# Selection masks written between block copies, scores kept in place, six buffers for squares, another order of the products in the pairs

**Profiler page.** How to read it: one execution, slowest core, us unless ns; L and a number is a source line. 1 busy time by engine, 2 the same in 40 slices (tenths; PEclk the granted TensorE clock), 3 DMA queues, 4 the chain that set the end, 5 groups by cost and what they waited for, 6 DMA issues and landing times. The chain is left out here.

```text
span 1947.3 us, 34185 instructions
## 1 busy us (share of the span) xinstructions
PE 1753.6 (90%) x14152; PEld 1418.9 (73%) x14152; DVE 1132.0 (58%) x2145; ACT 766.1 (39%) x1207; POOL 316.8 (16%) x291
## 2 busy tenths in 40 slices
PE   7978899999669967888759999999999999999896
PEld 7736676677547756877647878888888888888785
DVE  2469998876346634667634646644446654444755
ACT  3264754563245533333134433322233332223441
POOL 1101232223022210122212111000021000000422
PEclk9998899998879988999779999999999999999998
DMA  3101133453011032120054322333332333333222
GB/s 131 33 3 49 36 111 111 124 180 112 1 56 44 12 132 95 47 91 15 14 189 141 97 87 98 98 97 98 97 96 90 119 103 103 98 96 95 80 76 87
DMA packets 87434, 167.56 MB, mean 86 GB/s; under 512 B 7216, under 2 KB 47824, under 8 KB 87280
## 3 DMA queue, kind: packets, MB, share of 16 engines
q1 hardware_dynamic: 86704, 164.32, 26.3%
q10 hardware_dynamic: 576, 1.05, 0.2%
HBM read 136.51 MB, written 28.84 MB: 85 GB/s over the span
## 5 line engine op out<-in xcount | busy, mean ns | idle before, releaser
L602 PE MATMUL acc<-h_hi,w_hi 128*128 128x512 f32 x768 | 304.6, 397 | 21.9 <-DVE w_lo L670 15.9
L604 PE MATMUL acc<-h_hi,w_lo 128*128 128x512 f32 x768 | 300.9, 392 | 0.0
L603 PE MATMUL acc<-h_lo,w_hi 128*128 128x512 f32 x768 | 300.8, 392 | 0.0
L506 ACT ACTIVATE w_hi<-w_raw 128x1024 fp32r<-128x1024 f32 x160 | 168.4, 1053 | 143.5 <-DMA w_raw<-w_ffn 143.5
L670 DVE TENSOR_TENSOR w_lo<-w_raw,w_hi 128x1024 fp32r<-128x1024 f32 x160 | 206.5, 1291 | 7.5 <-ACT w_hi L506 7.5
L602 PE MATMUL acc<-ffn_hi_lo,w_hi 128*128 128x512 f32 x512 | 200.3, 391 | 1.3 <-DVE ffn_hi_lo L718 1.3
L603 PE MATMUL acc<-ffn_hi_lo,w_hi 128*128 128x512 f32 x512 | 199.2, 389 | 0.0
L604 PE MATMUL acc<-ffn_hi_lo,w_lo 128*128 128x512 f32 x512 | 199.2, 389 | 0.0
L602 PEld LDWEIGHTS acc<-h_hi,w_hi 128*128 128x128 f32 x768 | 145.3, 189 | 55.0 <-DVE w_lo L670 16.7
L237 PE MATMUL z_acc<-h_hi,w_in_hi 128*128 128x512 f32 x416 | 167.7, 403 | 8.4 <-PEq L1821 8.4
L297 POOL TENSOR_TENSOR post_squares_total<-post_squares_total,post_squares 128x512 f32<-128x512 f32 x40 | 57.0, 1425 | 694.2 <-ACT post_squares L290 692.8
(11 more groups left out here) (303 smaller groups left out, 3537.6 us busy)
## 6 DMA issues: line engine op xcount, KB each, us to landing
w_raw<-w_ffn SPq DMA_DIRECT2D x128, 512.0 KB, 3.5
w_in_raw<-w_in SPq DMA_DIRECT2D x31, 512.0 KB, 3.7
rwkv_factors<-rs_then_masks_and_values SPq DMA_DIRECT2D x28, 512.0 KB, 6.4
factors<-rwkv_factors SPq DMA_DIRECT2D x32, 448.0 KB, 6.8
w_raw<-w_out SPq DMA_DIRECT2D x16, 512.0 KB, 3.6
w_raw<-w_gate SPq DMA_DIRECT2D x16, 512.0 KB, 3.5
rs_then_masks_and_values<-xT SPq DMA_DIRECT2D x16, 256.0 KB, 7.5
x<-xT SPq DMA_DIRECT2D x16, 256.0 KB, 4.0
```

What stands on the lines that cost most here:

```text
L506: act.activation(wh[:, g % RING, :], w_raw[:, g % RING, :], ACT.Copy).then_inc(rounded, 1)
L602: pe.matmul(out, w_hi, a_hi, start=first, stop=False)
L603: pe.matmul(out, w_hi, a_lo, start=False, stop=False)
L604: return pe.matmul(out, w_lo, a_hi, start=False, stop=last)
```

**Starting point.**

| | us |
|---|---|
| median of 3 runs | 1954.29 |
| profiled execution, its own time | 1948.95 |
| its span | 1947.3 |
| TensorE busy in the span | 1753.6 (90%) |
| VectorE busy | 1132.0 (58%) |
| ScalarE busy | 766.1 (39%) |
| TensorE busy in 500 to 525 us / 525 to 550 us (of 25) | 16.93 / 3.78 |
| VectorE busy in 225 to 250 / 275 to 300 us (of 25) | 24.32 / 24.62 |
| from one block copy to the next, starts (469.77 and 480.65 us) | 10.88 |
| VectorE's reciprocal of a pair, 128x1024 | 6.55 |

**Reference program.**

```python
h = rms_norm(x, norm_mix_pre[i])
z = h @ w_in[i]                                    # one joint projection
z_rwkv, z_dsa = z[..., :RWKV_COLS], z[..., RWKV_COLS:]
y_rwkv = rwkv7_time_mix(z_rwkv, ...)               # token shift, decays, 8 heads of 64
y_dsa = dsa_attention(z_dsa, ...)                  # scores of an index, top 256 keys, softmax
mix = jnp.concatenate([y_rwkv, y_dsa], axis=-1) @ w_out[i]
x = x + rms_norm(mix, norm_mix_post[i])            # then a feed-forward and a gated layer
# of dsa_attention, per block of 64 queries:
act = relu(einsum('bqhd,bsd->bqsh', qib, ki) * idx_scale)
score = einsum('bqsh,bqh->bqs', act, wib)
score = where(key_pos < chunk_end, score, -inf)
_, sel = lax.top_k(score, topk)                    # 256 keys, ties by position
bias = table[t5_bucket(sel - q_pos)]
# of rwkv7_time_mix:
z = z + (z_prev - z) * mu
a = sigmoid(a0 + za @ a2);  g = sigmoid(zg) @ g2   # rate: sigmoid(w0 + tanh(zw) @ w2)
kk = kk / maximum(sqrt(sum(kk * kk)), 1e-12)
```

**Change tried.**

- `project_index`: the second half's squares have six buffers in place of three, and three tiles of the index key lie in them; TensorE makes three sums of squares ahead of the first block and the others two rows earlier; the loads of the first two weight tiles come behind each half of x, and the second is rounded between two rows. The last weight tile is rounded, and its remainder made, in `index_scores`.
- Pairs: TensorE multiplies a pair's first block between the norm and decay products and the one for a; the gate's product waits for the decay alone. ScalarE copies that first block between its two sigmoids, and does its share of the bits behind the next pair's squares; VectorE does the next pair's shift before the bits.
- Bits: 20 before block 22 become 16, with 16 in blocks 22 to 27 (12 in 22 to 25 before).
- Bias of the positions: two heads in each of blocks 22 to 25 in place of eight in block 24.
- The selection is written over the scores in place of two alternating tiles, and ScalarE writes two masks in each of blocks 28, 29 and 30, in place of six at the end.

```diff
--- before.py
+++ after.py
...
         normed = ctx.sb("normed_x", [P, 2, HALF], F32)
-        nx = [StreamedNorm(nc, ctx, f"pre{h}", common, 3) for h in range(NH)]
+        nx = [StreamedNorm(nc, ctx, f"pre{h}", common, (3, 6)[h]) for h in range(NH)]
         ident = common[3]
...
         ln_eps = ctx.sb("ln_eps", [P, 1], F32)
-        zki = ctx.sb("z_index_key", [P, SEQ], F32)
-        kt = ctx.sb("index_key_by_time", [P, TILES, P], F32)
-        twice = ctx.sb("index_key_twice", [P, TILES, 2, IDX], F32)
+        zki, kt, twice = [nx[1].sq[:, 2 * n:2 * n + 2, :].rearrange("p a c -> p (a c)") for n in range(3)]
+        kt = kt.rearrange("p (t f) -> p t f", t=TILES)
+        twice = twice.rearrange("p (t d f) -> p t d f", t=TILES, d=2)
         st6, mv = ctx.sb("ki_stats", [P, TILES, 6], F32), ctx.sb("ki_mean_var", [P, TILES, 2], F32)
...
                     sp.dma_start(x[:, k, cut[h]], io["xT"][:, k, cut[h]]).then_inc(x_loaded[h][k], 16)
-                    if h == 0 and k % 4 == 3:
-                        sp.dma_start(w.raw[:, k // 4, :], io["w_in"][ORDER[k // 4]]).then_inc(w.loaded[k // 4], 16)
+                sp.dma_start(w.raw[:, h, :], io["w_in"][ORDER[h]]).then_inc(w.loaded[h], 16)
             sp.dma_start(idx_ln[:, :], io["idx_ln"]).then_inc(ln_loaded, 16)
...
                 act.wait_ge(*((w.multiplied, j + 3) if h else (half_done, j + 1)))
+                if n == 0:
+                    act.wait_ge(nx[1].summed, KB)
                 act.activation(to, acc[:, n % 2, :], ACT.Copy).then_inc(copied, 1)
...
             nx[0].take_root(act)
-            w.start_rounding(act)
-            for k in range(3):
+            act.wait_ge(w.loaded[0], 16)
+            act.activation(w.hi[0][:, :], w.raw[:, 0, :], ACT.Copy).then_inc(w.rounded, 1)
+            for k in range(4):
                 square(1, k)
...
                 round_row(0, k)
-                if k + 3 < KB:
-                    square(1, k + 3)
+                if k + 4 < KB:
+                    square(1, k + 4)
+                if k == 4:
+                    act.wait_ge(w.loaded[1], 16)
+                    act.activation(w.hi[1][:, :], w.raw[:, 1, :], ACT.Copy).then_inc(w.rounded, 1)
             nx[1].take_root(act)
...
                 round_row(1, k)
-                if k == 2:
+                if k == 3:
                     copy(0)
...
                 copy(n)
-                if h == 1 and j + 2 < INDEX_BLKS + 2:
+                if h == 1 and j + 2 < INDEX_BLKS + 1:
                     w.round(act, j + 2, (j + 2) // 2, j % 2)
...
             w.start_remainders(pool)
-            for j in range(2, INDEX_BLKS + 2):
+            for j in range(2, INDEX_BLKS + 1):
                 w.remainder(pool, j, j % 2)
...
             nx[0].spread_inverse(pe, 0)
+            for k in range(3):
+                nx[1].sum(pe, k)
             for n, (j, h) in enumerate(units):
...
                 for k in range(KB):
-                    if n == 0:
-                        nx[1].sum(pe, k)
+                    if n == 0 and 3 <= k + 2 < KB:
+                        nx[1].sum(pe, k + 2)
                     if j == 0:
...
     BITS = 32
-    BITS_AT = {WA: (0, 1, 2), G: (3, 4), FIRST_PAIR: (5, 6), FIRST_PAIR + 1: (7, 8), FIRST_PAIR + 2: (9, 10, 11)}
-    BITS_OF_PAIR = [(12, 13), (14, 15), (16, 17), (18, 19)]
-    BITS_AT.update({22: (20, 21, 22), 23: (23, 24, 25), 24: (26, 27, 28), 25: (29, 30, 31)})
-    BIAS_AT = 24
+    BITS_AT = {WA: (0, 1, 2), G: (3, 4), FIRST_PAIR: (5, 6), FIRST_PAIR + 1: (7, 8), FIRST_PAIR + 2: (9,)}
+    BITS_OF_PAIR = [(10,), (11, 12), (13,), (14, 15)]
+    BITS_AT.update({22: (16, 17, 18), 23: (19, 20, 21), 24: (22, 23, 24), 25: (25, 26, 27), 26: (28, 29), 27: (30, 31)})
+    BIAS_AT = {j: (2 * (j - 22), 2 * (j - 22) + 1) for j in range(22, 22 + HEADS // 2)}
+    MASKS_AT = {28: (0, 1), 29: (2, 3), 30: (4, 5)}
     with Scope(nc) as ctx:
...
         one = ctx.sb("one", [P, 1], F32)
-        above, equal, rank = (diff, csum), (before, wa), sg
+        equal, rank = (before, wa), sg
         table, onehot = kk[0:32, :].rearrange("b (h q) -> b h q", h=HEADS), sq[0:32, 0:BVEC]
...
                     store_z(j)
-                if j == BIAS_AT + 1:
+                if j == max(BIAS_AT) + 1:
                     sp.wait_ge(bias_out, HEADS + 1)
...
                 act.activation(root[:, :], ps_k[:, :], ACT.Sqrt).then_inc(rooted, 1)
-                act.wait_ge(low_rank, p * 3 + 2)
+                act.wait_ge(low_rank, p * 3 + 1)
                 need(act, done, p)
                 act.activation(rate, ps_w[:, :], ACT.Sigmoid, bias=par[:, W0:W0 + 1]).then_inc(gates, 1)
+                round_weights(b + 1)
+                copy(b)
+                act.wait_ge(low_rank, p * 3 + 2)
                 act.activation(a, ps_a[:, :], ACT.Sigmoid, bias=par[:, A0:A0 + 1]).then_inc(gates, 1)
-                round_weights(b + 1)
                 act.wait_ge(summed, p * 2 + 2)
...
                 act.activation(e_c[:, :], csum[:, :], ACT.Exp, scale=-KAPPA).then_inc(exped, 1)
-                copy(b)
                 round_weights(b + 2)
...
                 act.activation(out[:, GATE, :], ps_g[:, :], ACT.Copy).then_inc(gate_copied, 1)
-                counts(BITS_OF_PAIR[p])
                 copy(b + 1)
...
                     square_kk(p + 1)
+                counts(BITS_OF_PAIR[p])
                 copy(b + 2)
...
                 copy(j)
-                if j == BIAS_AT:
-                    for h in range(HEADS):
-                        act.wait_ge(biased, h + 1)
-                        act.activation(vec[:, h, :], ps_b[:, h % 2, 0:BVEC], ACT.Copy).then_inc(bias_copied, 1)
+                for h in BIAS_AT.get(j, ()):
+                    act.wait_ge(biased, h + 1)
+                    act.activation(vec[:, h, :], ps_b[:, h % 2, 0:BVEC], ACT.Copy).then_inc(bias_copied, 1)
                 if j > FIRST_V:
                     copy_values(j - 1)
-            copy_values(BLKS - 1)
-            for j, t in enumerate(tiles):
-                act.wait_ge(selected, j + 1)
-                act.wait_ge(skewed, 16 * HEADS)
-                act.activation(mask[t][:, :], above[j % 2][:, 0:(t + 1) * P], ACT.Copy, scale=-NEG, bias=NEG).then_inc(mask_out, 1)
+                if j == BLKS - 1:
+                    copy_values(j)
+                for n in MASKS_AT.get(j, ()):
+                    act.wait_ge(selected, n + 1)
+                    act.wait_ge(skewed, 16 * HEADS)
+                    act.activation(mask[tiles[n]][:, :], score[tiles[n]][:, :], ACT.Copy, scale=-NEG, bias=NEG).then_inc(mask_out, 1)
...
                     remainder(b + n)
-            for j in range(FIRST_Q + 4, BIAS_AT + 2):
+            for j in range(FIRST_Q + 4, BLKS):
                 remainder(j)
-            for h in range(HEADS):
-                pool.wait_ge(bias_copied, h + 1)
-                pool.tensor_tensor(vec[:, h, 1:BVEC], vec[:, h, 1:BVEC], vec[:, h, 0:1].broadcast_to([P, BVEC - 1]), ALU.subtract).then_inc(bias_out, 1)
-            pool.wait_ge(bias_out, HEADS)
-            pool.memset(vec[:, :, 0:1], 0.0).then_inc(bias_out, 1)
-            for j in range(BIAS_AT + 2, BLKS):
-                remainder(j)
+                for h in BIAS_AT.get(j - 1, ()):
+                    pool.wait_ge(bias_copied, h + 1)
+                    pool.tensor_tensor(vec[:, h, 1:BVEC], vec[:, h, 1:BVEC], vec[:, h, 0:1].broadcast_to([P, BVEC - 1]), ALU.subtract).then_inc(bias_out, 1)
+                if j - 1 == max(BIAS_AT):
+                    pool.wait_ge(bias_out, HEADS)
+                    pool.memset(vec[:, :, 0:1], 0.0).then_inc(bias_out, 1)
...
                 by_half(ps_w, w2a2[0:N, :], wa[0:N, :]).then_inc(low_rank, 1)
+                multiply(b)
                 pe.wait_ge(rooted, p + 1)
                 by_half(ps_a, w2a2[N:P, :], wa[N:P, :]).then_inc(low_rank, 1)
-                multiply(b)
-                pe.wait_ge(gates, p * 2 + 2)
+                pe.wait_ge(gates, p * 2 + 1)
                 by_half(ps_g, g2[:, :], sg).then_inc(low_rank, 1)
...
                 multiply(j)
-                if j == BIAS_AT:
+                if j in BIAS_AT:
                     pe.wait_ge(tables_loaded, 32)
-                    for h in range(HEADS):
-                        if h >= 2:
-                            pe.wait_ge(bias_copied, h - 1)
+                    for h in BIAS_AT[j]:
+                        need(pe, bias_copied, h - 1)
                         pe.matmul(ps_b[:, h % 2, 0:BVEC], table[:, h, :], onehot, start=True, stop=True).then_inc(biased, 1)
...
                 link(dve.reciprocal(inv[:, :], root[:, :]))
-                dve.wait_ge(gates, p * 2 + 2)
+                dve.wait_ge(gates, p * 2 + 1)
                 dve.tensor_tensor_scan(csum[:, :], keep[:, :], rate, 0.0, ALU.mult, ALU.add).then_inc(summed, 1)
...
                 link(dve.tensor_scalar(one_less_ka[:, :], par[:, K_A:K_A + 1], -1.0, 1.0, ALU.mult, ALU.add))
```

(17 more changed lines are left out.)

**Estimate beforehand.** TensorE was taken to set the pace up to 518 us, with gaps, then stand until the masks are done. Tail 16, pairs 18, bias 7, index stage 3 and sums one or two gave 1954.3 - 45: 1909 us, range 1896 to 1925.

**After the run.** Faster: a run takes 3.0% less time than it did.

The changed kernel takes 1897.13 us (median of 4 runs, 1895.68 to 1897.55), the kernel before 1955.8 us in the same comparison (4 runs, 1951.07 to 1958.05): a ratio of 0.9702, with a 95% interval of 0.9682 to 0.9722. The profiled executions took 1895.68 and 1948.95 us, with spans of 1894.0 and 1947.3 us, so that the two traces hold 53.3 of the 58.7 us between the medians.

The account below looks back on a forecast made before the run.

Parts of the forecast that it names:

- a sum of minus 45: Whole kernel: tail 16, pairs 18, bias 7, index stage 3, earlier sums one or two us, taken off 1954.3 us.
- The tail: Behind the last value copy: selections in place, masks in blocks 28 to 30, only two masks left after it; minus 16 us.
- The pairs: Four pairs and their start: shift first, fewer bits, a block under the root; 45.4 us a pair to about 41; minus 18.
- a block under the root and reciprocal: In the pairs: with the shift first and fewer bits, should cover most of the 8.0 us behind the root.
- the rival theory: In the pairs, fewer bits bring the gain: order alone 1950 us or more, old bits about 1912; no chance given.
- The risk that the prediction named: In the pairs, a waits for a whole block on TensorE, which could lengthen each pair by up to 10.9 us.
- Bias and the bits moved back: Spreading the bias removes its 4.8 us wait and most slower clock, minus 7; four bits fit between blocks of 10.9 us.
- The start: Index stage no longer waits for the last remainder, minus 3 us; the earlier sums save one or two.

**Why the prediction was right, and what it mis-sized.**

The forecast was 1909 us, by a sum of minus 45; measured were 1897.13, which is 58.7 us below the 1955.8 of the kernel before beside it. The direction and each place of gain were right. The cause of the outcome is that gaps in TensorE's work were closed at four places. By TensorE's own marks in the two traces they gave 4.5 us at the start, 20.6 in the stretch of the four pairs of heads, 7.5 in the blocks behind it and 16.9 in the tail behind the last block, 49.5 us in all, against the 45 of the sum. That the time itself fell into the range of 1896 to 1925 us is partly luck: it lies 1.1 us above the lower end, and a second measurement of the same kernel gave 1894.12.

**The tail: predicted minus 16, found minus 16.9.** From the last block copy to the first scaled queries it was 28.35 us and is 11.46. VectorE makes six selections, and had two alternating tiles to write them to; they came free only when ScalarE, in order, was behind all block copies. With the selections written over the scores and nothing else changed in the kernel before, TensorE's wait there fell from 26.4 to 11.9 us and the kernel from 1949.75 to 1928.27 us. With all six masks put back at the end of the changed kernel the wait was 11.7 instead of 9.5 us. So the place to write to was the cause; the place in ScalarE's order gave 2 us.

**The pairs: predicted minus 18, found minus 17.2 up to the end of VectorE's chain in the fourth pair, minus 20.6 up to TensorE's last product of block 21.** The prediction put TensorE's work on a block under ScalarE's square root and VectorE's reciprocal, and took two bits of the threshold from the pairs and two from ahead of them. The size was about right (its 45.4 us a pair is the widest of three, 45.1, 44.3 and 45.4), and the step "a block under the root and reciprocal" holds only together with the other half. From the copy of block 8 to VectorE's last product of the fourth pair (us):

| | old deal of the bits | new deal |
|---|---|---|
| old order of TensorE and ScalarE | 179.3 (the kernel before) | 173.0 (shift already ahead of the bits) |
| new order | 175.3 (on the kernel before), 175.3 (on the changed one) | 162.2 (the change) |

To TensorE's first product of block 22, in the same places, it is 192.3 and 188.9, 179.7 and 179.7, and 171.8. The new order alone, on the kernel before, took it from 1944.48 to 1942.08 us (ratio 0.9988, 0.9969 to 1.0007), which is no difference beyond the measurement. With the new order in place, the old bits cost 13 us (1910.45); with the new bits in place, the old order costs 10 us (1907.36). The reason is that two chains feed each other. VectorE's chain with two bits takes 42.7 us a pair even when it hardly waits; TensorE needs 40.4. As long as the bits are there VectorE sets the pace, whatever TensorE's order. With the bits gone and TensorE still waiting for each root, the blocks come late, by the waits of 5.9 us and by the lower clock behind them, and VectorE stands 14.1 us in front of its shifts, each of which starts with the copy it reads. Only both changes let TensorE run at 40.36 us a pair without a gap. The prediction counted the bits and the order in one sum and did not say that neither would bring much without the other. While testing this, I expected the order alone to give 18 us and the old bits to cost 2 to 8; both numbers were wrong, and the rival theory, that the bits taken off VectorE's chain are what counts, came nearer in both runs; it fails in the third, where the order put back cost 10 us. The risk that the prediction named, a whole block ahead of the product for a, came to 0.6 us of waiting by VectorE in all.

**What carries the gain past the pairs.** The weights of block 23 are loaded behind the seven stores of the fourth pair; from VectorE's last product to their rounding it takes 17.8 us before and after. In the kernel before this had 2.6 us to spare: the remainder of block 23 was ready at 406.04 us, and TensorE came to it at 408.63. With the new order alone TensorE came to block 22 at 385.97 instead of 397.75 us, 11.8 earlier, then stood still for 7.1 us and began block 23 at 404.11, 4.5 us earlier than before: most of the lead was given back. The prediction had no term for this. It hurt little, because the change moves VectorE's end as well, by 21.7 us: what is left is a wait of 1.4 us for the bias tables, which are loaded behind the same stores, and in this profile a slower clock behind it.

**Bias and the bits moved back: predicted minus 7 and nothing, found minus 7.5 by TensorE's marks (block 21 to block 30), minus 10.8 counted from the rounding of block 23.** The size was right and the account behind it was not. The prediction took a wait of 4.8 us and some slower clock. The rows of TensorE show more, kernel before (all bias products, then the start of block 25):

```profile
430.49 1.55 PE L1250 MATMUL ps_a_and_norm_and_bias<-kk_squared,kk 32*128 32x384 f32 x4
436.89 3.56 PE L1250 MATMUL ps_a_and_norm_and_bias<-kk_squared,kk 32*128 32x384 f32 x5 [4.85 <-ACT rs_then_masks_and_values L1162]
439.61 5.32 PE L1250 MATMUL ps_a_and_norm_and_bias<-kk_squared,kk 32*128 32x384 f32 x8
444.86 0.80 PE L237 MATMUL z_acc<-h_hi,w_in_hi 128*128 128x512 f32 x1
```

Kernel after, one of the four places:

```profile
411.84 1.55 PE L1257 MATMUL ps_a_and_norm_and_bias<-kk_squared,kk 32*128 32x384 f32 x4
413.32 0.50 PE L237 MATMUL z_acc<-h_hi,w_in_hi 128*128 128x512 f32 x1
```

Before, 14.4 us lie between the first bias product and the next block, and that block takes 13.8 us instead of 10.9, at the lower clock: 17.3 us in all. After, each two heads take 1.5 us, 5.9 together; with them came the wait of 1.4 us for the tables and the slower clock behind it, about 1.6 us. The wait of 4.8 us is only ScalarE's lag: three bits of 3.8 us kept it 11.4 us on each block, so that it copied block 24 at 435.45, 5 us after TensorE had ended it. What the prediction left out is the handover behind that wait. Timeline of ScalarE, kernel before:

```profile
435.45 1.00 ACT L1104 ACTIVATE z_v<-z_acc 128x1024 f32<-128x1024 f32 x1
436.36 0.86 ACT L1162 ACTIVATE rs_then_masks_and_values<-ps_a_and_norm_and_bias 128x384 f32<-128x384 f32 x2
...
444.96 0.49 ACT L1162 ACTIVATE rs_then_masks_and_values<-ps_a_and_norm_and_bias 128x384 f32<-128x384 f32 x1 [0.79 <-PE ps_a_and_norm_and_bias L1250]
```

There are two places for eight results. So each of the last six heads takes 1.3 us, a copy of 0.49 and a wait of 0.79 for the next product, and no block runs meanwhile. TensorE's granted clock from 425 to 450 us was 0.67 before; where the changed kernel makes these products it is 0.93 (375 to 400 us) and 1.00 (400 to 450). No run took the bias alone, so that the 7.5 us are read from the traces and not isolated. The bits moved back fitted, as predicted: blocks 26 to 28 are 10.9 us apart.

**The clock.** Behind its wait of 6.7 us at the first root the kernel before ran at the lower level of 1.2 GHz for a while. Its TensorE timeline:

```profile
231.29 0.63 PE L239 MATMUL z_acc<-h_hi,w_in_lo 128*128 128x512 f32 x1
231.72 0.63 PE L237 MATMUL z_acc<-h_hi,w_in_hi 128*128 128x512 f32 x1
...
236.54 0.39 PE L238 MATMUL z_acc<-h_lo,w_in_hi 128*128 128x512 f32 x1
236.78 0.40 PE L239 MATMUL z_acc<-h_hi,w_in_lo 128*128 128x512 f32 x1
```

Starts are 0.43 us apart first, and 0.23 to 0.24 us from 236 us on. With no wait in the stretch of the pairs, the changed kernel has none of this: its granted clock from 225 to 250 us is 1.00, before it was 0.79. The clock by itself is not the cause of the gain there: with the new order alone it was 1.00 from 225 to 400 us as well, and the kernel was 2.4 us faster. The Trainium skill ("TensorE: Matmul & The Clock Gate", Part 1) says that the default state is throttled and activity releases the throttle, and gives 426.7 ns from start to start at 512 columns in the cold state; the trace agrees, with 0.43 us. For the warm state the page gives 215.7 ns; here a block of 48 products takes 10.88 us, 227 ns each, and the measurement decides.

**The start: predicted minus 4 to 5, found minus 4.5** at the copy of block 8. At the last copy of the first stage 2.5 us are gained (104.54 and 102.03 us); the rest comes with TensorE's wait at the start of the index stage, 4.3 us before and 0.9 now, since that stage no longer follows the last remainder on GpSimd.

**What stays open.** The traces put 49.5 us ahead of the first scaled queries, where the code differs. The rest, up to 58.7, is not explained by any change of code: 3.8 us lie in unchanged stages of the two traces, and the kernel before itself had medians of 1955.8, 1944.48 and 1949.75 us in three comparisons. The changed kernel was 58.7 us below the first (1897.13) and 55.6 below the third (1894.12); beside the second, the variant nearest to it, with the masks at the end, was 48.0 us below (1896.48).

**What to carry to other kernels.**

When two engines feed each other in a loop, take the busy time of each in one period before summing the gains: here a new order gave nothing measurable while the other engine filled its period, and less work on that engine gave little while the first one still waited in order. A result that must wait for a slot behind another engine's queue wants its own place, or the place of its input, more than an earlier turn in that queue. And where work that ping-pongs between two engines stands between two big blocks, measure from block to block on the engine that sets the pace: its cost was 17.3 us where the list of waits showed 4.8.

**What the runs showed of the hardware.**

- The stage of the chunks between attention and output projection, the same code in all eight profiles, took between 266.9 and 274.3 us from the load of its table of constants to the first load of the projection's weights (273.35 before, 272.44 after). The 24 runs of the kernel before lay between 1936.12 and 1958.05 us. A difference of a few microseconds of this kernel is therefore better read at fixed marks of the traces: the stretch from block 8 to the fourth pair was 162.15 and 162.18 us in the two profiles of the changed kernel, and 175.27 and 175.29 us in the two kernels with the new order and the old bits.
- Seven stores of 512 KB take about 9.5 us to issue, and the load behind them is usable 17.8 us after the last product of VectorE (16.5 us after the first store's issue), in the kernel before and after alike. In the changed kernel the DMA engines are at 90% or more in every slice of that time (365 to 377 us) and move 248 to 312 GB/s; at their mean of 284 GB/s eight transfers of 512 KB take 14.8 us (an estimate), most of the 16.5.
- Whether a short wait brings the lower clock differed between two executions of the same kernel. In one profile TensorE waited 1.37 us for the bias tables, and 2 us later its products stood 0.43 us apart for 3 us; from the first product of block 23 to the first of block 24 it took 14.2 us. In the other the wait was 0.67 us, no product was slow, and the same stretch took 12.6 us.
